# Moving three steps of a state-space mixer's hand-written pipeline: the input's scaling, the output's sum, and the weight split

## The chip, the cores and the metric

The kernel runs on one core of one Trainium2 chip. TensorE (PE) multiplies, VectorE (DVE) and ScalarE (ACT) work element by element, GpSimd (POOL) does the same and issues some of the DMAs, and SyncE (SP) issues the others. Each engine executes its own instructions in the order in which they are written, and semaphores hold them together. The metric is the device time of one execution in microseconds; 2144.06 us is the median of three runs of the kernel before (2140.28 to 2144.48).

## The reference

Two transformer-like blocks run one after the other on 512 tokens of 1024 features. The part that the change touches lies between them: the first block's final norm, then the mixer of the second block's first layer, cut here to what matters.

```python
h = rms_norm(h, final_norm_g)            # end of the first block: the x of the second
# second block, layer 0
hn = rms_norm_2(x, ssm_norm)
u = hn @ w_in                            # 1024 x 1024
# per chunk of 128 tokens, 64 groups of 16 channels, 64 complex states each:
#   bu = B_bar u ; x_t = A_bar x_{t-1} + bu_t ; y = Re(C x)
y = y + d_skip * u
g = gelu(y)
val, gate = split(g @ w_glu, 2)          # 1024 x 2048
x = x + val * sigmoid(gate)
# then the convolutional FFN of layer 0, attention, FFN of layer 1
```

## The kernel before

All matmuls are done in fp32 at three passes: a weight tile and an activation tile are each split into a high part and the rest, and PE sums hi by hi, hi by lo and lo by hi. The weights come as 308 **units** of 128 x 1024 numbers, in one numbered stream. For each unit SP loads `raw` (two buffers), ACT copies it into `w_hi` (`split_hi`, L418, with the instruction on L422), DVE subtracts to get `w_lo` (`split_lo`, L424, instruction on L426), and PE does 24 matmuls of 128 x 512 (L440). `split_ahead` (L429) splits the unit two behind the one that is being multiplied. `w_hi` and `w_lo` have four buffers each, and `split_lo` waits until `split_hi` of the same unit is done.

The mixer is a software pipeline written out by hand, with KT + 2 = 10 iterations over eight tiles m. Each engine has its own list for iteration i:

- **PE** (L2261 to L2270): the 24 matmuls of unit i of the input projection; `mixer_states_pe(i-1)` (L1326, its matmuls on L1335); `mixer_back_pe(i-2)` (L1339, matmuls on L1345 and L1347), which gives the mixer's output for tile i-2 in PSUM and waits for the states of that tile; `mixer_tables_pe(i)` (L1308, on L1314 and L1321), which waits for two tables that POOL loads from HBM (`ev` on L1297, `cp` on L1300).
- **DVE** (L2153 to L2175): `split_lo` of unit i+2; scaling of the projected tile into `st_u` (L2164); `mixer_scan_dve(i-1)` (L1408, with the scan on L1415); `mixer_out_dve(i-2)` (L1427, four instructions on L1430), which waits for `mixer_back_pe(i-2)` and raises `ys_ok`; `mixer_states_dve(i-1)` (L1419, six instructions on L1119 to L1125), which raises `xs_ok`; `mixer_lo_dve(i-3)` (L1433, on L1435).
- **ACT** (L2031 to L2043): ten small copies that spread `st_u` (L1370), the copies `v_l` and `t_l` (L1355, L1362), `split_hi` of unit i+3, and then `mixer_back_act(i-2)` (L1382): it waits for `ys_ok`, applies gelu (L1386), gathers the tile in ten small copies (L1391) and writes `a_hi` (L1394).
- **POOL** (L1919 to L1940): six of the spreading copies (L1376), the two table loads for tile i+1 after `xs_ok` of tile i-1, and six of the gathering copies (L1402).

After it the gated linear unit takes 16 weight units (`U_GLU`, 104 to 119). Its first unit waits tile by tile for `g_lo`, which `mixer_lo_dve` raises. In this loop DVE also does `final_form(m)` (L2145, instruction on L2147): it turns `h`, tile by tile, into the normed output of the first block, before `glu_dve(m)` (L1442) adds the mixer's result to it. `final_form` needs `rstd_f`, which is there from the mixer's iteration 0 on. The semaphore `h_fin` counts the tiles of `h` that are done; the first eight counts are `final_form`'s, the next eight come at the end of the second block's layer 0.

On POOL, behind the mixer's last gathering copies, `p_raw` is loaded, three sums of squares follow, and once `h_fin` has reached 16 the tables `spread2` and `onehot` are loaded, for the attention.

Of the kernel before, what the change touches and what calls it, by code (L numbers as in the profile page):

```python
# [16 lines left out]
KT = D // P  # L17
# [18 lines left out]
U_SSM = 96  # L36
# [88 lines left out]
def build(nc, A, out, ctx):  # L125
# [3 lines left out]
    def sem(name):  # L129
        return ctx.enter_context(nc.semaphore(name))  # L130
# [104 lines left out]
    with ExitStack() as c:  # L235
# [3 lines left out]
        spread2 = sb("spread2", [16, KT * P], F32, c)  # L239
# [30 lines left out]
    h_fin = sem("h_fin")  # L270
# [107 lines left out]
    tab_in = sem("tab_in")  # L378
# [50 lines left out]
    def split_ahead(e, u, split):  # L429
        if not (isinstance(u.i, int) and u.n() + 2 >= NU):  # L430
            split(e, u.ahead(2))
# [976 lines left out]
    def mixer_scan_dve(e, m):  # L1408
        e.wait_ge(v_mm, m + 1)
        z = [t2[:, k, 0:SEQ] for k in range(2)]  # L1410
        cmul(e, dve, z[0], z[1], rotation(m), (ps[:, 2, :], ps[:, 3, :]), T4(SEQ), -1)
        e.drain().then_inc(v_ev, 1)
        e.wait_ge(m4_ok, m + 2)
        for k in range(2):
            n = dve.did(e.tensor_tensor_scan(t0[:, k, 0:SEQ], m4[:, m % 2, :, :].rearrange("p q c -> p (q c)"),  # L1415
                                             t2[:, k, 0:SEQ], 0.0, ALU.mult, ALU.add))
        e.wait_ge(dve_did, n)

    def mixer_states_dve(e, m):  # L1419
        ge(e, y_mm, m)  # L1420
        q4 = lambda t: t.rearrange("p (q c) -> p q c", q=4)
        x = [x_s[:, k, :, 1:P + 1] for k in range(2)]
        cmul(e, dve, x[0], x[1], [q4(t) for t in rotation(m)], (q4(t0[:, 0, 0:SEQ]), q4(t0[:, 1, 0:SEQ])),
             [q4(t) for t in (t1[:, 0, 0:SEQ], t1[:, 1, 0:SEQ], t2[:, 0, 0:SEQ], t2[:, 1, 0:SEQ])])
        e.drain().then_inc(xs_ok, 1)
# [448 lines left out]
    @block.gpsimd  # L1874
    def _(e):
        e.memset(eps5[:, :], 1e-5).then_inc(consts_ok, 1)
        e.memset(eps6[:, :], 1e-6).then_inc(consts_ok, 1)
        e.memset(eps_o[:, :], 1e-6 / (1.0 - LAM) ** 2).then_inc(consts_ok, 1)
        e.memset(eps_f[:, :], 1e-11).then_inc(consts_ok, 1)
        e.memset(ones_e[:, :], 1e-6).then_inc(consts_ok, 1)  # L1880
        e.wait_ge(consts_ok, 5)
        for m in range(KT):
            e.wait_ge(h_in[m // 2], 16)
            if m:
                e.wait_ge(sq_ok, m)
            ge(e, stat_mm, m - 1)
            e.tensor_tensor(sq[:, m % 2, :], h[:, m, :], h[:, m, :], ALU.mult).then_inc(sq_ok, 1)
        e.wait_ge(sq_ok, 8)
        e.memset(v1[:, :, :, :, HD:HD + 1], 1.0).then_inc(consts_ok, 1)
        e.memset(v1m[:, :, :, :], 0.0).then_inc(consts_ok, 1)  # L1890
        e.wait_ge(consts_ok, 7)
        for hh in range(2):
            e.memset(v1m[32 * hh:32 * hh + META, :, hh, HD:HD + 1], 1.0).then_inc(consts_ok, 1)
        e.wait_ge(consts_ok, 9)
        system_pool(e)
        e.wait_ge(f_ok, 3)
        e.dma_start(fall, cum8[:, :]).then_inc(fall_out, 16)
        e.wait_ge(fall_out, 16)
        fall_load(e, 0)
        fall_load(e, 1)  # L1900
        e.dma_start(spread1[:, :], A["spread"][:, 0:SEQ]).then_inc(spread_in, 16)
        system_powers_pool(e)
        fall_load(e, 2)
        fall_load(e, 3)
        e.wait_ge(h1_lo, 4)
        e.dma_start(b_in_[:, :, :, :], A["ssm_bc"][:, 0:2, :, :]).then_inc(bc_in, 16)
        e.dma_start(c_raw[:, :, :, :], A["ssm_bc"][:, 2:4, :, :]).then_inc(bc_in, 16)
        for m in range(1, KT):
            sum_pool(e, 1, m)
        tables_pool(e)  # L1910
        tables_out(e)
        for m in range(8):
            matrices_pool(e, m)
        tables_stored(e)
        for m in range(2):
            ev_load(e, m)
            cp_load(e, m)
        for m in range(1, KT):
            sum_pool(e, 3, m)  # L1919
            sum_pool(e, 2, m)  # L1920
        e.memset(m4[:, :, :, 0:1], 0.0).then_inc(m4_ok, 1)
        e.wait_ge(m4_ok, 1)
        for m in range(KT):
            ge(e, ut_p, 6 * m)
            decay_pool(e, m)
            e.wait_ge(m4_ok, m + 2)
            e.wait_ge(unit_ev, U_SSM + m + 1)
            spread_pool(e, m)
            if m == 0:
                cp_load(e, 2)  # L1930
            if m and m < KT - 1:
                e.wait_ge(xs_ok, m)
                ev_load(e, m + 1)
                if m >= 2:
                    e.wait_ge(y_mm, m - 1)
                    cp_load(e, m + 1)
            if m >= 2:
                e.wait_ge(ut_p, 6 * m + 6)
                mixer_back_pool(e, m - 2)
        for m in (6, 7):  # L1940
            mixer_back_pool(e, m)
        e.wait_ge(g_lo, 8)
        e.dma_start(p_raw[:, :, :], A["pT"][:, 0, :, :]).then_inc(p_in, 16)
        for n in (4, 5, 6):
            for m in range(1, KT):
                sum_pool(e, n, m)
        e.wait_ge(h_fin, 16)
        e.dma_start(spread2[:, :], A["spread"]).then_inc(tab_in, 16)
        e.dma_start(onehot, A["onehot"]).then_inc(tab_in, 16)

        e.wait_ge(tab_ok, 2)
        e.dma_start(scratch, tab[0:8, :]).then_inc(tab_out, 16)
        e.wait_ge(tab_out, 16)
        bias_load(e, 0)
        for b in (1, 2):
            for m in range(KT):
                qk_pool(e, b, m)
        fence(e, 1)
        for p in range(1, 8):
            bias_load(e, p)  # L1960
        fence(e, 2)
        e.wait_ge(hn_lo, 8)
        e.dma_start(p_raw[:, :, :], A["pT"][:, 1, :, :]).then_inc(p_in, 16)
        for n in (7, 8):
            for m in range(1, KT):
                sum_pool(e, n, m)

    @block.scalar
    def _(e):
# [30 lines left out]
        for m in range(KT):  # L2000
            u = Unit(U_OUT1 + m)
# [14 lines left out]
        for s in range(16):  # L2016
            u = Unit(U_FF + 48 + s)
# [3 lines left out]
            else:  # L2021
                m = s - 8
# [4 lines left out]
                square_act(e, 3, m, vec("final_norm", m))  # L2027
                square_act(e, 2, m)

        split_ahead(e, Unit(U_SSM), split_hi)  # L2030
        for i in range(KT + 2):  # L2031
            if i < KT:
                u = Unit(U_SSM + i)
                if i == 0:
                    root_act(e, 3, eps_f)
                    root_act(e, 2, eps5)
                e.wait_ge(unit_ev, u.n(1))
                spread_act(e, i)
                mixer_front_act(e, i)
                if i + 1 < KT:  # L2040
                    split_ahead(e, u.ahead(1), split_hi)
            if i >= 2:
                mixer_back_act(e, i - 2)  # L2043
        for m in range(KT):
            u = Unit(U_GLU + 2 * m)
# [34 lines left out]
        for m in range(KT):  # L2080
            u = Unit(U_WO + m)
# [8 lines left out]
    def _(e):  # L2090
# [24 lines left out]
        for m in range(KT):  # L2115
            u = Unit(U_OUT1 + m)
# [28 lines left out]
        def final_form(m):  # L2145
            e.wait_ge(sq_ok, square_no(2, m))
            e.scalar_tensor_tensor(h[:, m, REAL], h[:, m, REAL], vec("final_norm", m), rstd_f[:, :],  # L2147
                                   ALU.mult, ALU.mult).then_inc(h_fin, 1)
# [4 lines left out]
        for i in range(KT + 2):  # L2153
            if i < KT:
                split_ahead(e, Unit(U_SSM + i), split_lo)
            if i == 0:
                root_dve(e, 3)
                e.wait_ge(pads_ok, 4)
            if i < KT:
                u = Unit(U_SSM + i)  # L2160
                e.wait_ge(unit_mm, u.n(1))
                ge(e, ut_a, 10 * (i - 1))
                ge(e, ut_p, 6 * (i - 1))
                e.tensor_tensor(st_u[:, i % 2, :], ps[:, i % 2, :], rstd[:, 0:SEQ], ALU.mult).then_inc(unit_ev, 1)  # L2164
            if i == 0:
                root_dve(e, 2)
            if 1 <= i <= KT:
                mixer_scan_dve(e, i - 1)
            if i >= 2:
                mixer_out_dve(e, i - 2)  # L2170
            if 1 <= i <= KT:
                mixer_states_dve(e, i - 1)
            if i >= 3:
                mixer_lo_dve(e, i - 3)
        mixer_lo_dve(e, 7)  # L2175
        for m in range(KT):
            u = Unit(U_GLU + 2 * m)
            split_ahead(e, u, split_lo)
            split_ahead(e, u.ahead(1), split_lo)
            if m == 0:  # L2180
                final_form(0)
            e.wait_ge(h_fin, m + 1)
            glu_dve(e, u, m)
            if m + 1 < KT:
                final_form(m + 1)
            if m:
                x_dve(e, 3, m - 1, "ffn_norm0")
        x_dve(e, 3, KT - 1, "ffn_norm0")
# [28 lines left out]
        for m in range(KT):  # L2217
            u = Unit(U_WO + m)
# [197 lines left out]
```

## Time and profile before

| | us |
|---|---|
| median of three runs | 2144.06 |
| lowest and highest run | 2140.28, 2144.48 |
| the profiled execution's own time | 2140.28 |
| its span in the trace | 2138.1 |
| PE busy in the span | 2039.1 (95%) |
| DVE, ACT, POOL busy | 1229.7, 814.6, 463.9 |

The span is the time from the first to the last event in the trace; it is 2.2 us shorter than the execution's own time. The busy times of the engines overlap. PE's 95% is an average over stages: most of the weight units run back to back on PE, while in the mixer, from about 672 to 812 us, all four engines take part in turns. "Granted clock" (PEclk in the views) is the share of TensorE's full clock of 2.4 GHz that it was granted in a stretch; its two levels are 1.2 and 2.4 GHz, so 0.50 is the low level and 1.00 the high one.

### The profile page before, as it was taken

How to read it: one execution, taken by the hardware profiler on the slowest of the kernel's cores; microseconds unless marked ns; L12 is line 12 of the kernel's file. 1: busy time of each engine (PE TensorE's matmuls, PEld its weight loads, DVE VectorE, ACT ScalarE, POOL GpSimd, SP SyncE). 2: the span in 40 equal slices, each digit the busy share in tenths (PEclk: the TensorE clock that was granted, in tenths of full speed). 3: DMA queues.
4: the chain of work that ended last, by engine and by line, in shares of the span. 5: the costliest groups of instructions: out<-in, count | busy, mean ns of one | idle time of the engine just before them, and what ended most of it. 6: DMA issues, size and time to landing. Idle time of an engine off the chain costs nothing.

```text
span 2138.1 us, 26620 instructions
## 1 busy us (share of the span) xinstructions
PE 2039.1 (95%) x9680; PEld 1621.2 (76%) x9680; DVE 1229.7 (58%) x1695; ACT 814.6 (38%) x1245; POOL 463.9 (22%) x626
## 2 busy tenths in 40 slices
PE   8999999999999879999999989999888999999988
PEld 8998688888887767877878877655664877877877
DVE  5445355556355994577375557533485577365555
ACT  4323232122135884344243235322364444243333
POOL 3200039998815451100000011011100100000010
PEclk9999699999999999999999999999897999999999
DMA  4221023264442322222223233212100222223222
GB/s 151 90 73 61 20 89 102 90 214 155 165 164 82 140 100 89 89 87 90 99 89 109 79 108 99 76 62 68 50 26 21 79 88 95 92 99 109 79 98 99
DMA packets 54866, 201.69 MB, mean 94 GB/s; under 512 B 6438, under 2 KB 6950, under 8 KB 53740
## 3 DMA queue, kind: packets, MB, share of 16 engines
q1 hardware_dynamic: 47132, 166.39, 23.3%
q0 software_dynamic: 7632, 33.91, 4.4%
q8 instruction: 67, 1.10, 0.2%
q14 instruction: 35, 0.29, 0.0%
HBM read 184.51 MB, written 15.77 MB: 94 GB/s over the span
## 4 chain that ended last, share of the span: by engine, by line
PE 87%; DVE 9%; ACT 1%; issue 1%; DMA 1%; POOLq 0%; POOL 0%; SPq 0%; DVEq 0%; ACTq 0%
PE ps L440 69%; PE ps L612 7%; PE ps L762 2%; PE ps L572 1%; PE ps L833 1%; PE ps L554 1%; DVE t L1779 1%; PE ps L1755 1%; DMA cp<-mix_cp 1%; PE ps L793 0%; PE ps L819 0%; DVE rstd L535 0%; DVE t L564 0%; PE ps L1746 0%; DVE pp L1595 0%
## 5 line engine op out<-in xcount | busy, mean ns | idle before, releaser
L440 PE MATMUL ps<-x_hi,w_hi 128*128 128x512 f32 x1280 | 512.3, 400 | 2.7 <-DVE w_lo L426 2.6
L440 PE MATMUL ps<-x_lo,w_hi 128*128 128x512 f32 x1280 | 507.6, 397 | 0.0
L440 PE MATMUL ps<-x_hi,w_lo 128*128 128x512 f32 x1280 | 505.4, 395 | 0.0
L426 DVE TENSOR_TENSOR w_lo<-raw,w_hi 128x1024 fp32r<-128x1024 f32 x308 | 401.1, 1305 | 175.2 <-ACT w_hi L422 174.8
L422 ACT ACTIVATE w_hi<-raw 128x1024 fp32r<-128x1024 f32 x308 | 321.7, 1048 | 215.5 <-DMA raw<-in_wstream 131.9
L440 PE MATMUL ps<-a_hi,w_hi 128*128 128x512 f32 x864 | 345.0, 399 | 10.8 <-DVE pp L1595 4.8
L440 PE MATMUL ps<-a_lo,w_hi 128*128 128x512 f32 x864 | 342.5, 396 | 0.0
L440 PE MATMUL ps<-a_hi,w_lo 128*128 128x512 f32 x864 | 342.4, 396 | 0.0
L440 PEld LDWEIGHTS ps<-x_hi,w_hi 128*128 128x128 f32 x1280 | 241.6, 189 | 84.0 <-issue 23.1
L440 PEld LDWEIGHTS ps<-x_hi,w_lo 128*128 128x128 f32 x1280 | 241.7, 189 | 55.5
L440 PEld LDWEIGHTS ps<-x_lo,w_hi 128*128 128x128 f32 x1280 | 241.4, 189 | 55.2 <-issue 1.2
L499 POOL TENSOR_TENSOR t<-t,sq 128x512 f32<-128x512 f32 x49 | 71.3, 1456 | 965.1 <-ACT sq L490 964.0
L440 PEld LDWEIGHTS ps<-a_hi,w_hi 128*128 128x128 f32 x864 | 163.6, 189 | 58.5 <-issue 7.1
L440 PEld LDWEIGHTS ps<-a_hi,w_lo 128*128 128x128 f32 x864 | 163.8, 190 | 38.7
L440 PEld LDWEIGHTS ps<-a_lo,w_hi 128*128 128x128 f32 x864 | 163.7, 190 | 38.4 <-issue 0.5
L1087 DVE TENSOR_TENSOR h<-h,ps 128x512 f32<-128x512 f32 x96 | 65.8, 685 | 193.4 <-PE ps L440 186.0
L1473 ACT ACTIVATE t<-t,vecs 128x512 f32<-128x512 f32 x88 | 71.8, 816 | 240.9 <-DVE t L1501 240.9
L1507 DVE SCALAR_TENSOR_TENSOR t<-t,vecs 128x512 f32<-128x512 f32 x88 | 66.2, 752 | 75.3 <-ACT t L1473 75.3
L1501 DVE TENSOR_TENSOR t<-ps,rstd 128x512 f32<-128x512 f32 x88 | 60.9, 692 | 79.2 <-PE ps L440 78.6
L514 ACT ACTIVATE x_hi<-h,vecs 128x512 fp32r<-128x512 f32 (+1 forms) x56 | 40.0, 722 | 112.7 <-DVE h L1087 100.3
L612 PE MATMUL ps<-x_hi,w_hi 128*128 128x264 f32 x384 | 80.1, 290 | 0.1
L612 PE MATMUL ps<-x_hi,w_lo 128*128 128x264 f32 x384 | 78.3, 285 | 0.0
(360 smaller groups left out, 2540.4 us busy)
## 6 DMA issues: line engine op xcount, KB each, us to landing
raw<-in_wstream SPq DMA_DIRECT2D x308, 512.0 KB, 3.3
ev<-mix_ev POOLq DMA_DIRECT2D x8, 1024.0 KB, 5.1
mix_cp<-c_p POOLq DMA_DIRECT2D x8, 640.0 KB, 3.4
cp<-mix_cp POOLq DMA_DIRECT2D x8, 640.0 KB, 6.7
mix_ev<-v_b POOLq DMA_DIRECT2D x8, 512.0 KB, 3.5
fall<-fall POOLq DMA_DIRECT2D x4, 544.0 KB, 5.4
h<-in_xT SPq DMA_DIRECT2D x4, 528.0 KB, 6.7
mix_ev<-e_r POOLq DMA_DIRECT2D x1, 2048.0 KB, 10.0
```

The lines of the kernel that those rows point to most:

```text
L422: e.activation(w_hi[:, u.slot, :], raw[:, u.c % 2, :], ACT.Copy).then_inc(hi_ok, 1)
L426: e.tensor_tensor(w_lo[:, u.slot, :], raw[:, u.c % 2, :], w_hi[:, u.slot, :], ALU.subtract)\
L440: last = e.matmul(ps[:, bank, :], wt[:, u.slot, w], x[:, k0 + k, 0:SEQ], start=(k == 0 and n == 0), stop=(k == kt - 1 and n == 2))
L499: e.tensor_tensor(SUM_AT[n], SUM_AT[n], sq[:, k % 2, 0:SEQ], ALU.add).then_inc(sum_ok, 1)
L514: e.activation(hi[:, m, 0:cols], src, ACT.Copy, scale=scale).then_inc(xhi_ok, 1)
L554: e.matmul(ps[0:16, 5, :], win[:, 32 * w + 15 - 2 * m:32 * w + 31 - 2 * m], sq[:, k % 2, 0:SEQ], start=(m == 0), stop=(m == 7)).then_inc(h ...
L612: last = e.matmul(ps[:, wide_bank(u, half), 0:HALF], wt[:, u.slot, w], x[:, k, half * HALF:(half + 1) * HALF], start=(k == 0 and n == 0), ...
L762: ins = e.matmul(ps[:, u.slot, :], wt[:, u.slot, w], x[:, k, :], start=(first and k == order[0] and n == 0), stop=(last and k == order[-1] ...
L1087: i = e.tensor_tensor(h[:, m, REAL], h[:, m, REAL], ps[:, u.slot, :], ALU.add)
L1473: e.activation(t1[:, s % 2, 0:SEQ], t0[:, s % 2, 2:SEQ + 2], ACT.Identity, bias=vec(f"ffn_b{layer}", c), scale=vec(f"ffn_w{layer}", 88 + c ...
L1501: e.tensor_tensor(t0[:, s % 2, 2:SEQ + 2], ps[:, u.slot, :], rstd[:, 0:SEQ], ALU.mult).then_inc(unit_ev, 1)
L1507: n = dve.did(e.scalar_tensor_tensor(y, t0[:, s % 2, 1:SEQ + 1], vec(f"ffn_w{layer}", 44 + c), y, ALU.mult, ALU.add))
```

## The change

It moves instructions and adds or removes none. There are four edits:

1. DVE does `final_form(i-1)` in the mixer's iteration i, right behind `mixer_states_dve(i-1)`, and no longer in the loop of the gated linear unit, where the wait for `h_fin` goes too.
2. DVE does `mixer_states_dve(i-1)` ahead of `mixer_out_dve(i-2)`.
3. ACT does its `split_hi` at the start of an iteration, and no longer between `mixer_front_act` and `mixer_back_act` of the iteration before; the unit is the same.
4. POOL issues the load of `spread2` ahead of that of `p_raw`, and not after the three sums of squares.

```diff
@@ gpsimd
         e.wait_ge(g_lo, 8)
+        e.dma_start(spread2[:, :], A["spread"]).then_inc(tab_in, 16)
         e.dma_start(p_raw[:, :, :], A["pT"][:, 0, :, :]).then_inc(p_in, 16)
...
         e.wait_ge(h_fin, 16)
-        e.dma_start(spread2[:, :], A["spread"]).then_inc(tab_in, 16)
         e.dma_start(onehot, A["onehot"]).then_inc(tab_in, 16)
@@ scalar
-        split_ahead(e, Unit(U_SSM), split_hi)
         for i in range(KT + 2):
             if i < KT:
                 u = Unit(U_SSM + i)
+                split_ahead(e, u, split_hi)
...
                 spread_act(e, i)
                 mixer_front_act(e, i)
-                if i + 1 < KT:
-                    split_ahead(e, u.ahead(1), split_hi)
             if i >= 2:
                 mixer_back_act(e, i - 2)
@@ vector
             if 1 <= i <= KT:
                 mixer_scan_dve(e, i - 1)
+                mixer_states_dve(e, i - 1)
+                final_form(i - 1)
             if i >= 2:
                 mixer_out_dve(e, i - 2)
-            if 1 <= i <= KT:
-                mixer_states_dve(e, i - 1)
             if i >= 3:
                 mixer_lo_dve(e, i - 3)
...
-            if m == 0:
-                final_form(0)
-            e.wait_ge(h_fin, m + 1)
             glu_dve(e, u, m)
-            if m + 1 < KT:
-                final_form(m + 1)
```

DVE's rows in the middle of the mixer, the end of one iteration and the start of the next (`x_s` is what `mixer_states_dve` writes, L1430 is `mixer_out_dve`, L1435 is `mixer_lo_dve`, L426 is `split_lo`; the line of `final_form` is L2145 in the new file):

```order
 L1415 SCALAR_TENSOR_TENSOR t<-m,t 128x512 x2
-L1430 SCALAR_TENSOR_TENSOR u_t<-u_t,vecs,ps 128x128 x4
 L1119 TENSOR_TENSOR t<-ev,t 128x512
 L1120 TENSOR_TENSOR t<-ev,t 128x512
@@ -501,7 +504,9 @@
 L1124 TENSOR_TENSOR x_s<-t 128x4x128
 L1125 TENSOR_TENSOR x_s<-t 128x4x128
+L2145 SCALAR_TENSOR_TENSOR h<-h,vecs,rstd_f 128x512
+L1430 SCALAR_TENSOR_TENSOR u_t<-u_t,vecs,ps 128x128 x4
 L1435 TENSOR_TENSOR a_lo<-sq,a_hi 128x512
 L426 TENSOR_TENSOR w_lo<-raw,w_hi 128x1024
```

The four instructions of L1430 moved from ahead of the six of the states to behind them, and one instruction of `final_form` came in between.

ACT's rows at the same place, the end of one iteration's front and the start of the next (L422 is `split_hi`, L1386 to L1394 are `mixer_back_act`, L1370 is the spreading of the next tile):

```order
 L1362 ACTIVATE t_l<-ps 32x4x32
-L422 ACTIVATE w_hi<-raw 128x1024 [waits unit_mm,raw_in1]
 L1386 ACTIVATE u_t<-u_t 128x512 [waits ys_ok]
 L1391 ACTIVATE sq<-u_t 32x128 [waits g_lo,ge_ok]
 L1391 ACTIVATE sq<-u_t 32x128 x9
 L1394 ACTIVATE a_hi<-sq 128x512 [waits un_p,un_a]
+L422 ACTIVATE w_hi<-raw 128x1024 [waits unit_mm,raw_in1]
 L1370 ACTIVATE u_t<-st_u 32x128 [waits unit_ev]
```

The copy that makes `w_hi` moved from ahead of gelu to behind `a_hi`. It moves so in five places, for units 101 to 105; for the first three units of the mixer's loop no `mixer_back_act` lies between the old place and the new one.

DVE's rows at the mixer's end and the start of the gated linear unit (L1444 and L1446 are `glu_dve`):

```order
 L1435 TENSOR_TENSOR a_lo<-sq,a_hi 128x512 x2
 L426 TENSOR_TENSOR w_lo<-raw,w_hi 128x1024 x2
-L2147 SCALAR_TENSOR_TENSOR h<-h,vecs,rstd_f 128x512
 L1444 TENSOR_TENSOR t<-ps,t 128x512
 L1446 TENSOR_TENSOR h<-h,t 128x512
-L2147 SCALAR_TENSOR_TENSOR h<-h,vecs,rstd_f 128x512
 L426 TENSOR_TENSOR w_lo<-raw,w_hi 128x1024 x2
```

`final_form` is gone from here, once ahead of the first tile and once behind each of the others.

## Rows read from the trace of the kernel before

**Rows 1.** A stretch: us, then busy of each engine, clock, DMA share, GB/s

```profile
713.00:812.00 99.00, 77.61 (x506) 68.16 (x505) 83.50 (x131) 83.46 (x180) 54.60 (x93) 0.93 0.29 113
```

**Rows 2.** DVE in order of time, the mixer: start us, us, instruction

```profile
712.12 1.23 DVE L426 TENSOR_TENSOR w_lo<-raw,w_hi 128x1024 fp32r<-128x1024 f32 x1
...
743.45 1.22 DVE L426 TENSOR_TENSOR w_lo<-raw,w_hi 128x1024 fp32r<-128x1024 f32 x1
...
752.01 1.12 DVE L1430 SCALAR_TENSOR_TENSOR u_t<-u_t,vecs,ps 128x128 f32<-128x128 f32 x4
753.05 0.69 DVE L1119 TENSOR_TENSOR t<-ev,t 128x512 f32<-128x512 f32 x1
...
757.01 0.69 DVE L1435 TENSOR_TENSOR a_lo<-sq,a_hi 128x512 fp32r<-128x512 f32 x1
757.62 1.22 DVE L426 TENSOR_TENSOR w_lo<-raw,w_hi 128x1024 fp32r<-128x1024 f32 x1
...
772.28 1.22 DVE L426 TENSOR_TENSOR w_lo<-raw,w_hi 128x1024 fp32r<-128x1024 f32 x1
...
797.03 0.78 DVE L1125 TENSOR_TENSOR x_s<-t 128x512 f32<-128x512 f32 x1
```

**Rows 3.** Who waited for whom, 670 to 812 us: total, times, longest

```profile
DVE w_lo L426 <- ACT w_hi L422: 5.5, 3, 5.0
...
PE ps L1321 <- DMA cp<-mix_cp: 4.5, 4, 1.6
...
ACT a_hi L1394 <- POOL sq L1402: 3.0, 3, 1.7
PE ps L1314 <- DMA ev<-mix_ev: 2.9, 4, 1.2
...
DVE t L1119 <- PE ps L1335: 2.0, 3, 1.1
...
DVE st_u L2164 <- PE ps L440: 1.3, 1, 1.3
```

**Rows 4.** DVE in order of time, in the gated linear unit

```profile
841.63 0.75 DVE L2147 SCALAR_TENSOR_TENSOR h<-h,vecs,rstd_f 128x512 f32<-128x512 f32 x1
842.29 0.75 DVE L520 SCALAR_TENSOR_TENSOR x_lo<-h,vecs,x_hi 128x512 fp32r<-128x512 f32 x1
```

**Rows 5.** ACT in order of time, an iteration and the mixer's end

```profile
739.49 1.06 ACT L422 ACTIVATE w_hi<-raw 128x1024 fp32r<-128x1024 f32 x1
...
804.12 0.63 ACT L1386 ACTIVATE u_t<-u_t 128x512 f32<-128x512 f32 x1 [3.57 <-DVE u_t L1430]
...
809.30 0.63 ACT L1394 ACTIVATE a_hi<-sq 128x512 fp32r<-128x512 f32 x1
809.83 1.99 ACT L422 ACTIVATE w_hi<-raw 128x1024 fp32r<-128x1024 f32 x2
```

**Rows 6.** DVE in order of time, the mixer's end

```profile
802.96 1.12 DVE L1430 SCALAR_TENSOR_TENSOR u_t<-u_t,vecs,ps 128x128 f32<-128x128 f32 x4 [4.33 <-PE ps L1347]
...
810.90 2.36 DVE L426 TENSOR_TENSOR w_lo<-raw,w_hi 128x1024 fp32r<-128x1024 f32 x2 [0.26 <-ACT w_hi L422]
```

**Rows 7.** The chain that ended last: start us, us, what

```profile
810.71 90.23 PE ps L440 x387
```

**Rows 8.** Stretches, columns as in rows 1

```profile
743.45:757.62 14.17, 11.97 (x79) 10.34 (x79) 13.79 (x22) 11.98 (x26) 9.31 (x16) 1.00 0.41 159
792.00:798.00 6.00, 0.05 (x1) 0.08 (x1) 5.79 (x12) 3.79 (x9) 3.13 (x3) 0.50 0.00 0
```

**Rows 9.** POOL in order of time: the last two groups of gathering copies

```profile
794.75 5.08 POOL L1402 COPY sq<-u_t 32x128 f32<-32x128 f32 x6 [6.44 <-issue]
804.87 2.71 POOL L1402 COPY sq<-u_t 32x128 f32<-32x128 f32 x6 [5.04 <-issue]
```

**Rows 10.** POOL's loads and their waiter: one line each, min/median/max ns

```profile
L1948 POOL DMA_DIRECT2D spread<-in_spread x1: 537/537/537, 1342.3 to 1342.3; - x1
...
L2283 PE MATMUL ps<-t,rel x2: 589/590/592, 1393.8 to 1394.3; 33*8 33x512 f32 x2
```

## The prediction, as it was recorded before the changed kernel ran

> **What bounds the kernel now.** I read the busy times first: PE is busy 95% of the span, and outside the mixer a weight unit follows the last one without a gap, so an edit pays or costs only where PE stands still. I then cut out the stretch of the mixer: from 713 to 812 us PE is busy 77.61 of 99 us, DVE 83.50 and ACT 83.46 [rows 1]. No engine is the bound alone; they run as a ring. DVE in order of time gives the ring's beat. One whole iteration goes from one `w_lo` to the next, 743.45 to 757.62, 14.17 us [rows 2], and in it DVE is busy 13.79 us, ACT 11.98, PE 11.97 [rows 8]. So in the steady state DVE is the bound, nearly without a gap. From the first `w_lo` that the change can reach, at 712.12, to the last, at 772.28, four iterations take 60.16 us, 15.04 each [rows 2]; the 0.9 us above 14.17 are waits of DVE for PE (2.0 and 1.3 us in total) and PE's for the tables `cp` and `ev` (4.5 and 2.9) [rows 3].
>
> The wait to look at is `w_lo` for `w_hi`: 5.5 us, of which one of 5.0 at the mixer's start [rows 3]. It is nearly free now, because ACT makes `w_hi` early: at 739.49 for the `w_lo` at 743.45 [rows 2, 5], ahead of gelu.
>
> **The change part by part.** Edit 3 alone looks harmless, and so does edit 2. Together they close a ring. I follow it in the new order. DVE ends iteration i with states, `final_form`, out. Out(i-2) raises `ys_ok`, on which ACT's gelu(i-2) waits. Behind gelu, in ACT's own queue, stand the ten gathers, `a_hi`, and only then the `w_hi` of unit i+3 of the mixer's stream. DVE starts iteration i+1 with the `w_lo` of just that unit. Between out and that `w_lo` DVE has only `a_lo`, about 0.61 us (757.01 to 757.62) [rows 2]. Before, out stood ahead of six instructions of the states, and `w_hi` did not stand behind gelu at all.
>
> What this stretch takes is measured in the trace, since at the mixer's end the same instructions already run in this order: out starts at 802.96 [rows 6], gelu at 804.12, `a_hi` at 809.30, `w_hi` at 809.83 [rows 5], `w_lo` at 810.90 [rows 6]. That is 810.90 - 802.96 = 7.94 us from out's start to the next `w_lo`.
>
> From `w_lo` to out's start in the new order: 743.45 to 752.01 is 8.56 up to the old place of out; out itself takes 753.05 - 752.01 = 1.04 and is now behind; states take 753.05 to 757.01, 3.96 [rows 2]; `final_form` takes 0.66, from its start to the next one's (841.63 to 842.29) [rows 4]. 8.56 + 3.96 + 0.66 = 13.18 us.
>
> New iteration: 13.18 + 7.94 = 21.12 us, in place of 15.04. DVE, while it waits, has everything else behind it: the scaling into `st_u`, on which ACT's and POOL's spreading waits, then PE's states. So nobody runs ahead.
>
> - First stall. Up to the `w_lo` at 712.12 only edits 1 and 2 act: two `final_form` (2 x 0.66) come in and one out (1.04) goes behind, so out(0) starts at 712.12 + 1.32 - 1.04 = 712.40, and `w_lo` of unit 101 at 712.40 + 7.94 = 720.34. Later by 8.22 us.
> - Four more iterations, to the `w_lo` of unit 105: 4 x 21.12 = 84.48 in place of 60.16, later by 24.32 us. PE's and DVE's small waits of today vanish in the long one.
> - The end. Iterations 8 and 9 have no unit to split. From the last `w_lo` (772.28) to the end of the last states (797.03 + 0.78 = 797.81) it is 25.53 us [rows 2]; one out fewer and one `final_form` more make it 25.15. After it, before: 12.90 us to the first PE row behind the last `a_lo` (810.71) [rows 7]. Now gelu(6) starts only after `final_form` and out, at + 0.66 + 0.1 (gap) + 1.16 (802.96 to 804.12), takes with its gathers and `a_hi` until + 5.81 (804.12 to 809.93), and gelu(7) behind it needs 6.59 (804.12 to 810.71) [rows 5 to 7]: 14.32 us. Together 1.42 - 0.38 = 1.04 us later.
>
> Sum: 8.22 + 24.32 + 1.04 = 33.58 us.
>
> What the edits bring in return. `final_form` leaves the gated linear unit, eight times 0.66 us of DVE; but there PE runs 90.23 us without a gap behind 810.71 [rows 7], so this is worth nothing, from 0 to the 5.3 us of DVE time if PE did wait for it somewhere. `xs_ok` comes about 1.04 us sooner in an iteration and with it POOL's loads; PE's waits for them, 7.4 us in all [rows 3], are shorter than the new stall and hidden in it: 0 here. Edit 4 puts one issue of 0.54 us ahead of the load of `p_raw` and takes it from ahead of `onehot`, where it was at 1342.3, while PE uses `onehot` at 1393.8 [rows 10]: 0, between -0.5 and +0.5.
>
> The dearest unknown is how long ACT's part of the stall is. It depends on POOL's six gathers: `a_hi` waited for them three times, 1.7 us at most [rows 3]. They took 5.08 us beside a busy DVE and 2.71 beside an idle one [rows 9]. In the new order DVE is idle then, so I take the value of the mixer's end. Bounds for the five stalls: from 5 x -0.6 (out's end to gelu and `w_hi` to `w_lo` hold semaphore gaps, and I allow as much as `a_lo`'s 0.61 for them) to 5 x +1.7, that is -3 to +8.5 us. A rule of the Trainium skill bears on it, in "SBUF — State Buffer", section "Who interferes with whom": a VectorE instruction with two SBUF inputs and a GpSimd instruction that reads SBUF keep each other out. By it the gathers beside an idle DVE take the short time, and the sum stays at 33.58; by rows 9's longer time it would be up to 42.1.
>
> Against its own execution of 2140.28 us the sum gives 2173.9. That execution was the fastest of the three; the median, 2144.06, is 3.8 above it, and with it the sum gives 2177.6. I take 2177.
>
> **The rivals.**
>
> *PE's clock becomes a second bound (slower still).* PE stood idle ahead of 798, and in 792 to 798 its granted clock was 0.50, the 1.2 GHz level; in the dense iteration it was 1.00, with 11.97 us busy [rows 8]. In a ring of 21.12 us PE has over 9 us of idle time per iteration, so it may fall each time. If all of PE's work ran at the low level it would need 2 x 11.97 = 23.9 us, which is 2.8 more than the ring: 5 x 2.8 = 14 us, 2191 in all. Against it: at 23.9 PE would have no idle time left, and a low clock in part of an iteration is covered by the 9 us. In "TensorE: Matmul & The Clock Gate", section "Part 1: The HAM clock gate", the Trainium skill says that the throttled state is the default and that activity releases it; by that rule a PE with gaps pays in every iteration, and this rival is the case in which it pays more than the slack.
>
> *POOL's gathers decide (slower still).* With the bound above, + 8.5: 2186.
>
> *Only DVE's extra work counts (about the same).* If the ring isn't closed, because ACT has its `w_hi` ready when DVE comes to it, the stall is nothing and only the eight `final_form` in a DVE-bound loop are left: + 5.3, less DVE's waits for PE of 3.3 that the earlier tables take away [rows 3], less about 1 at the end. That is + 1: 2145, not slower by what can be told. It decides if ACT's chain of gelu, gathers, `a_hi`, `w_hi` hides behind at least 7.3 us (7.94 - 0.61) of DVE's work between out and `w_lo`. For it: before the change there were 3.96 us of states there. Against it: now only `a_lo` is there, and both engines work in order.
>
> *The gated linear unit was secretly bound by DVE (faster).* Then 5.3 us come back against the third case: 2140. PE's 90.23 us without a gap speak against it.
>
> **How the numbers follow.** Forecast (the ring closes, 2177): 0.74, own range 2170 to 2186. Clock, 2191: 0.10. Gathers, 2186: 0.08. Extra work alone, 2145: 0.06. Faster, 2140: 0.02. The range of 8 in 10 takes in the forecast with its bounds (2140.28 + 33.58 - 3 = 2170.9 at the fast end), the gathers, and nearly all of the clock's case: 2169 to 2190. About 0.2%, 4.3 us, is what a measurement of this kernel can tell from no change. Slower 0.93, the same 0.05, faster 0.02.
>
> **What would show it.** In the changed kernel's list of waits, `w_lo` on `w_hi` should rise from 5.5 us to about 37 (five of 7.94 - 1.04 - 0.61 = 6.3 on top), and ACT's wait for out's `u_t` ahead of gelu should appear in the middle iterations. DVE's `w_lo` of units 101 to 105 should be 21.1 us apart, `final_form` right behind the last `x_s`, and the first gap-free PE stretch of the gated linear unit should begin at about 844 in place of 811 and still last 90 us. The forecast is wrong if the `w_lo` are less than 17 us apart; the clock's case holds if they are over 23 apart and PE's clock in those stretches is near 0.50 while DVE waits for PE. If the stretch behind the mixer shortens by more than 1 us, the worth of `final_form` there was misjudged.

## The result and the profile of the changed kernel

The changed kernel takes 2179.43 us (median of four runs, 2178.49 to 2179.73), the kernel before 2142.77 us beside it (2140.28 to 2144.48). The ratio is 1.0167, with a 95% interval of 1.0154 to 1.0179: 36.7 us slower. The forecast was 2177, range 2169 to 2190. The result lists 17 executions of the changed kernel in all, from 2173.99 to 2182.86 us, with a median of 2178.52.

First the stretches of the changed kernel (us, then busy of PE, PEld, DVE, ACT, POOL with counts, granted clock, DMA share, GB/s; PEld is PE's loading of weights, which overlaps its matmuls). The first four rows run from one `w_lo` to the next, from unit 101 to unit 105; the last row starts at the first matmul of the gated linear unit (GLU) that had waited for the last `a_lo`:

```profile
724.47:745.35 20.88, 13.56 (x78) 11.70 (x77) 14.24 (x23) 13.47 (x29) 7.06 (x15) 0.92 0.30 108
745.35:766.20 20.85, 15.98 (x88) 14.05 (x87) 14.23 (x22) 13.46 (x29) 7.05 (x15) 0.84 0.30 108
766.20:787.06 20.86, 16.29 (x91) 14.35 (x90) 14.24 (x23) 13.44 (x29) 7.05 (x15) 0.84 0.30 107
787.06:807.91 20.85, 16.09 (x92) 14.16 (x91) 14.24 (x23) 13.46 (x29) 7.06 (x15) 0.84 0.29 108
...
848.00:854.00 6.00, 6.00 (x14) 4.80 (x15) 2.36 (x2) 2.40 (x3) 1.04 (x2) 0.50 0.60 174
```

An iteration takes 20.86 us instead of the 14.17 of [rows 8], yet DVE is busy 14.24 us in it, where it was 13.79. Nothing became much slower; every engine now stands still for a part of each iteration. What each stood waiting for is in the list of waits of the same stretch, 670 to 860 us (who, for whom: us in total, times, longest):

```profile
POOL ev L1297 <- DVEq L1425: 43.4, 6, 7.2
DVE w_lo L426 <- ACT w_hi L422: 37.4, 8, 6.9
ACT u_t L1386 <- DVE u_t L1430: 35.3, 8, 6.8
...
PE ps L1345 <- DVE u_t L1430: 28.6, 6, 7.5
```

The first row is POOL's wait for `xs_ok`. The next two are the ring: DVE waits for ACT's weight copy 37.4 us, in place of the 5.5 in [rows 3], and ACT's gelu waits for DVE's out 35.3 us. The last row is a wait that the prediction did not name; it returns below.

One turn of the ring, DVE first, then ACT (start us, us, instruction, idle before it and its releaser):

```profile
745.35 1.22 DVE L426 TENSOR_TENSOR w_lo<-raw,w_hi 128x1024 fp32r<-128x1024 f32 x1 [6.26 <-ACT w_hi L422]
...
751.24 2.34 DVE L1415 TENSOR_TENSOR_SCAN t<-m,t 128x512 f32<-128x512 f32 x2
...
757.58 0.75 DVE L2145 SCALAR_TENSOR_TENSOR h<-h,vecs,rstd_f 128x512 f32<-128x512 f32 x1
758.25 1.11 DVE L1430 SCALAR_TENSOR_TENSOR u_t<-u_t,vecs,ps 128x128 f32<-128x128 f32 x4
759.28 0.68 DVE L1435 TENSOR_TENSOR a_lo<-sq,a_hi 128x512 fp32r<-128x512 f32 x1
766.20 1.23 DVE L426 TENSOR_TENSOR w_lo<-raw,w_hi 128x1024 fp32r<-128x1024 f32 x1 [6.24 <-ACT w_hi L422]
...
759.40 0.63 ACT L1386 ACTIVATE u_t<-u_t 128x512 f32<-128x512 f32 x1 [4.91 <-DVE u_t L1430]
760.06 4.50 ACT L1391 ACTIVATE sq<-u_t 32x128 f32<-32x128 f32 x10
764.59 0.63 ACT L1394 ACTIVATE a_hi<-sq 128x512 fp32r<-128x512 f32 x1
765.13 1.04 ACT L422 ACTIVATE w_hi<-raw 128x1024 fp32r<-128x1024 f32 x1
```

Read it as a circle. Out starts at 758.25, gelu at 759.40, the gathers end at 764.56, `w_hi` starts at 765.13, `w_lo` at 766.20: 7.95 us. From `w_lo` at 745.35 to out at 758.25: 12.90 us. The prediction had 7.94 and 13.18.

The terms of the sum against the two profiled executions:

| term | predicted | measured, from the traces |
|---|---|---|
| first stall (first `w_lo` to that of unit 101) | +8.22 | 33.81 - 25.52 = +8.29 |
| four iterations (`w_lo` of unit 101 to that of 105) | +24.32 | 83.44 - 60.16 = +23.28 |
| the end (last `w_lo` to the last `a_lo`'s waiter on PE) | +1.04 | 40.09 - 38.43 = +1.66 |
| the mixer | +33.58 | 157.34 - 124.11 = +33.23 |
| the gated linear unit's PE run | 0 | 93.33 - 90.23 = +3.10 |

"First `w_lo`" is the one with which the mixer begins, at 686.60 before and at 690.66 after. The profiled executions differ by 2181.64 - 2140.28 = 41.36 us; 4.06 us of it lie ahead of the mixer, where the two programs are the same, and 0.97 behind the gated linear unit. In all other traces of this study the first `w_lo` is at 688.37 to 690.35, so the execution of [rows 1 to 10] was an early one, and 33.23 + 3.10 = 36.3 us is what answers to the 36.7 us between the medians.

### The profile page after: what moved, and what is told of

Same layout as the page of the kernel before. It is cut to its first block, busy times and chain, and to the rows that moved or that the text cites. A ratio compares the mean times of both kernels' runs of the same rounds, so it can differ in the third digit from the quotient of the medians.

```text
span 2179.8 us, 26612 instructions
## 1 busy us (share of the span) xinstructions
PE 2060.7 (95%) x9680; PEld 1639.1 (75%) x9680; DVE 1228.5 (56%) x1695; ACT 814.5 (37%) x1245; POOL 452.2 (21%) x626
## 4 chain that ended last, share of the span: by engine, by line
PE 84%; DVE 10%; ACT 3%; issue 2%; DMA 1%; POOLq 0%; POOL 0%; SPq 0%; DVEq 0%; ACTq 0%
PE ps L440 67%; PE ps L612 6%; PE ps L762 2%; PE ps L572 1%; ACT sq L1391 1%; PE ps L833 1%; PE ps L554 1%; DVE t L1779 1%; PE ps L1755 1%; DVE t L1415 1%; PE ps L819 1%; DVE t L1119 0%; DVE rstd L535 0%; DVE t L564 0%; DVE t L1122 0%
## 5 line engine op out<-in xcount | busy, mean ns | idle before, releaser
L426 DVE TENSOR_TENSOR w_lo<-raw,w_hi 128x1024 fp32r<-128x1024 f32 x308 | 401.6, 1306 | 211.5 <-ACT w_hi L422 211.4
L422 ACT ACTIVATE w_hi<-raw 128x1024 fp32r<-128x1024 f32 x308 | 321.5, 1048 | 216.6 <-DMA raw<-in_wstream 134.0
```

The lines of the kernel that those rows point to most:

```text
L422: e.activation(w_hi[:, u.slot, :], raw[:, u.c % 2, :], ACT.Copy).then_inc(hi_ok, 1)
L426: e.tensor_tensor(w_lo[:, u.slot, :], raw[:, u.c % 2, :], w_hi[:, u.slot, :], ALU.subtract)\
```

## The experiments

Each was compared with the kernel before on the same chip. "Mixer" is the time from the mixer's first `w_lo` to the first GLU matmul that had waited for the last `a_lo`; it was 124.11 us before.

### Which edit makes the loss

**Edit 3 alone**: DVE's order and POOL's as before.

```diff
-        split_ahead(e, Unit(U_SSM), split_hi)
         for i in range(KT + 2):
             if i < KT:
                 u = Unit(U_SSM + i)
+                split_ahead(e, u, split_hi)
...
                 mixer_front_act(e, i)
-                if i + 1 < KT:
-                    split_ahead(e, u.ahead(1), split_hi)
```

> Edit 3 alone (ACT's weight copy behind gelu, gathers and a_hi; DVE's order as before). The ring theory: 7.94 us from out's start to the next w_lo still hold, but the six instructions of the states (3.96) and a_lo (0.61) lie in them, so an iteration is 8.56 + 7.94 = 16.5 us in place of 15.04: four of them +5.8, the first one +2.9, the end 0; +8.8 us, about 2151.5, and w_lo waits for w_hi about 2.3 us each time. Rival, that the place of the copy alone makes the loss: +30 or more, 2173. Rival, that the copy's place costs nothing as long as out comes early: 2143.

Measured: 2166.82 us beside 2143.73, ratio 1.0112 (1.0096 to 1.0127), +23 us; mixer 146.29, that is +22.2. Both the size in the theory (8.8) and the rivals (30 and 0) missed. The trace says why. DVE, ACT and POOL of one iteration:

```profile
749.14 1.12 DVE L1430 SCALAR_TENSOR_TENSOR u_t<-u_t,vecs,ps 128x128 f32<-128x128 f32 x4
...
754.14 0.69 DVE L1435 TENSOR_TENSOR a_lo<-sq,a_hi 128x512 fp32r<-128x512 f32 x1
759.86 1.23 DVE L426 TENSOR_TENSOR w_lo<-raw,w_hi 128x1024 fp32r<-128x1024 f32 x1 [5.03 <-ACT w_hi L422]
...
750.96 4.54 ACT L1391 ACTIVATE sq<-u_t 32x128 f32<-32x128 f32 x10
758.25 0.63 ACT L1394 ACTIVATE a_hi<-sq 128x512 fp32r<-128x512 f32 x1 [2.75 <-POOL sq L1402]
...
754.34 0.53 POOL L1297 DMA_DIRECT2D ev<-mix_ev  x1 [8.27 <-DVEq L1425]
754.87 0.53 POOL L1300 DMA_DIRECT2D cp<-mix_cp  x1
755.44 2.72 POOL L1402 COPY sq<-u_t 32x128 f32<-32x128 f32 x6
```

The path from out to `w_lo` is 10.72 us here, not 7.94. ACT ends its ten gathers at 755.50 and then waits 2.75 us for POOL's six, which started only at 755.44: in POOL's queue they stand behind the loads of `ev` and `cp`, and those behind the wait for the states (`xs_ok`). With out ahead of the states, the ring goes through the states and POOL. An iteration takes 18.98 us.

**That reading, tested**: the same kernel, with POOL's gathers ahead of its loads.

```diff
+            if m >= 2:
+                e.wait_ge(ut_p, 6 * m + 6)
+                mixer_back_pool(e, m - 2)
             if m and m < KT - 1:
                 e.wait_ge(xs_ok, m)
                 ev_load(e, m + 1)
...
-            if m >= 2:
-                e.wait_ge(ut_p, 6 * m + 6)
-                mixer_back_pool(e, m - 2)
```

> Edit 3 alone (which took 23 us, not 8.8), and POOL does its six gathers ahead of its wait for xs_ok and its two table loads. If the missing 14 us are POOL's gathers, which stand behind the wait for xs_ok in its queue, a_hi no longer waits for them (2.75 us each time), the iteration falls from 18.98 to 16.3 us, and the time to about 2156. Rival, that it is the late tables (PE waits 2.4 us for ev in that run): the loads are now later still, and the time stays at 2167 or more.

Measured: 2159.61 us beside 2145.23, ratio 1.0067 (1.0052 to 1.0081); mixer 136.96, 9.3 us less than with edit 3 alone. The tables come later than ever and the time falls, so the rival is out as the cause of the 23 us. The iteration is 17.1 us, not 16.3. POOL's six copies now take longer, beside a busy DVE:

```profile
763.60 4.52 POOL L1402 COPY sq<-u_t 32x128 f32<-32x128 f32 x6 [5.53 <-issue]
768.42 0.53 POOL L1297 DMA_DIRECT2D ev<-mix_ev  x1 [0.30 <-POOL sq L1402]
```

They took 2.72 us at the later place, where DVE stood idle. But of this ACT feels little: its `a_hi` waits 0.15 us for them. Most of the missing 0.8 us stands ahead of gelu, in PE's and ACT's rows of the same turn:

```profile
756.42 1.85 PE L1314 MATMUL ps<-ident,ev 128*128 128x128 f32 x8 [2.34 <-DMA ev<-mix_ev]
...
761.04 1.78 ACT L1362 ACTIVATE t_l<-ps 32x512 f32<-32x512 f32 x4 [0.69 <-PE ps L1321]
762.84 0.64 ACT L1386 ACTIVATE u_t<-u_t 128x512 f32<-128x512 f32 x1
...
768.21 0.63 ACT L1394 ACTIVATE a_hi<-sq 128x512 fp32r<-128x512 f32 x1 [0.15 <-POOL sq L1402]
```

Out starts at 761.13 and gelu 1.71 us later, where it was 1.15 us with edit 3 alone, because ACT is still at its `t_l` copies. These had waited for PE, and PE for `ev`; the eight matmuls behind that wait then took 1.85 us, where they took 1.09 in the kernel before. In the first turn (719.40 to 735.69) ACT's `t_l` is not late, and it takes 16.29 us, as expected. So the late tables, with PE's slower matmuls behind them, cost this kernel about 0.6 us in each later turn, though they are not what made the 23 us.

**Edits 2 and 3** (no `final_form` in the mixer).

```diff
# on DVE; on ACT as in edit 3 above
+            if 1 <= i <= KT:
+                mixer_states_dve(e, i - 1)
             if i >= 2:
                 mixer_out_dve(e, i - 2)
-            if 1 <= i <= KT:
-                mixer_states_dve(e, i - 1)
```

> Edits 2 and 3, final_form left in the gated linear unit. The ring theory: the ring closes as in the changed kernel, an iteration is 20.87 - 0.66 = 20.2 us; the first stall is 1.3 less, four iterations 2.6 less, the end 1.7 less: 5.6 us under the changed kernel, 2174. Rival, that edit 1 is a necessary part of the loss: under 2160.

Measured: 2175.86 us, ratio 1.0145 (1.0131 to 1.0159); mixer 151.50, 5.8 us under the changed kernel's 157.34, where 5.6 was expected. The medians lie only 3.6 us apart (2175.86 and 2179.43); the execution that was traced took 2170.07, and a second trace below shows a part of the rest. Its `w_lo` are 20.2 us apart. Edit 1 is not needed for the ring; it adds 0.66 us to each turn.

**Edits 1, 2 and 4**, with ACT's copy in its old place.

```diff
# the changed kernel, on ACT:
+        split_ahead(e, Unit(U_SSM), split_hi)
...
-                split_ahead(e, u, split_hi)
...
+                if i + 1 < KT:
+                    split_ahead(e, u.ahead(1), split_hi)
```

> Edits 1, 2 and 4, with ACT's weight copy back in its old place ahead of gelu. The ring theory: no wait for w_hi beyond the 5.0 us at the mixer's start; DVE's iteration is 14.17 + 0.66 = 14.83 in place of 15.04, the first two iterations cost 1.3, the end 1.0: +1 to +3 us, about 2145. Rival, that final_form and the later gelu are what costs: over 2160. Rival, that the low clock and not the stall makes a part of the loss: PE's clock in the middle iterations stays near 0.84 and the time is 2150 or more.

Measured: 2149.57 us, ratio 1.0029 (1.0018 to 1.0039), +5.8 us; mixer 127.87, +3.8. The ring is gone: the weight copy's place is worth 31 of the 37 us in this order. The rival with the low clock is out too, as the granted clock is 1.00 in all four middle iterations. But the rest is more than the 1 to 3 us expected. DVE's iteration is 15.3 us, not 14.83, which makes 1.8 us in four of them; the mixer's end is 1.46 us longer, not 1.0; and PE's run in the gated linear unit takes 91.77 us, not 90.23. One of the middle iterations, with columns as above:

```profile
731.21:746.48 15.27, 13.06 (x88) 11.35 (x88) 14.89 (x23) 13.53 (x30) 10.43 (x15) 1.00 0.39 150
```

**Edit 2 alone.** Its diff is the one on DVE above.

> Edit 2 alone (states ahead of out on DVE). xs_ok and with it POOL's table loads come 1.04 us sooner, DVE's iteration stays 14.17 us of work. If DVE's waits for PE in the mixer (3.3 us) come from late tables, they go: -3.5 us, the end about -0.3: 2139. If they come from elsewhere: 2143, within 2 us.

Measured: 2145.59 us, ratio 1.0005 (0.9996 to 1.0014): no difference that can be measured, and no gain of 3.5. DVE has no wait left in the middle iterations, and still they take 14.62 us (744.87 to 759.49) instead of 14.17; DVE is busy 14.24 us in them instead of 13.79, which is the whole difference. DVE's rows and POOL's of that iteration:

```profile
753.42 0.72 DVE L1119 TENSOR_TENSOR t<-ev,t 128x512 f32<-128x512 f32 x1
754.06 0.90 DVE L1120 TENSOR_TENSOR t<-ev,t 128x512 f32<-128x512 f32 x1
754.88 0.89 DVE L1121 TENSOR_TENSOR t<-ev,t 128x512 f32<-128x512 f32 x1
755.70 0.68 DVE L1122 TENSOR_TENSOR t<-ev,t 128x512 f32<-128x512 f32 x1
...
749.44 5.79 POOL L1376 COPY u_t<-st_u 32x128 f32<-32x128 f32 x6
```

The same instruction takes 0.69 us alone and 0.90 while POOL's copies run (they end at 755.23). Six copies take 5.79 us here and 3.26 in the changed kernel. What edit 2 saves in waits it pays back in this: its four iterations take 60.19 us, those of the kernel before 60.16. The Trainium skill has a rule for such a slowdown in "SBUF — State Buffer", section "Who interferes with whom": a VectorE instruction with two SBUF inputs and a GpSimd instruction that reads SBUF contend for a shared read interface. The rows agree in part. L1120 and L1121 read two SBUF tensors (`ev` and `t`) and take 0.2 us longer just while POOL copies. The same lines with `ps`, which is in PSUM, as one input take 0.68 us beside POOL's gathers. But L1119 takes only 0.72 us beside the copies, and `w_lo`, which reads two SBUF tensors as well, takes 1.22 us beside the first of POOL's gathers and 1.22 or 1.23 us alone; in the kernel with POOL's gathers first it takes 1.37 us beside another of POOL's copies.

The mixer's end is 1.05 us longer with edit 2 alone, where 0.3 less was expected. The wait behind it is told below, with the forecast's term for the end.

### How long the ring is

**The changed kernel with the weight copy between gelu and the gathers.**

```diff
# inside mixer_back_act(m), right behind gelu
+        if between:
+            between()        # split_ahead of the unit that stood behind a_hi
```

The copies for the first three units stay at the start of the iteration. Out is L1432 in this file.

> The changed kernel with ACT's weight copy moved from behind a_hi to right behind gelu, ahead of the ten gathers. The ring theory: from out's start to the next w_lo only gelu and the copy are left, about 2.9 us in place of 7.98, so an iteration is 12.9 + 2.9 = 15.8 us; five stalls are 5.1 shorter each: 25 us under the changed kernel, about 2154. Rival, that the loss comes from what is late behind gelu (gathers, spreading, states): the time stays over 2170.

Measured: 2151.47 us, ratio 1.0030 (1.0018 to 1.0042); mixer 131.83, 25.5 us under the changed kernel's, where 25 was expected. An iteration is 15.96 us:

```profile
750.29 1.22 DVE L426 TENSOR_TENSOR w_lo<-raw,w_hi 128x1024 fp32r<-128x1024 f32 x1 [1.04 <-ACT w_hi L422]
763.49 1.11 DVE L1432 SCALAR_TENSOR_TENSOR u_t<-u_t,vecs,ps 128x128 f32<-128x128 f32 x4
766.25 1.23 DVE L426 TENSOR_TENSOR w_lo<-raw,w_hi 128x1024 fp32r<-128x1024 f32 x1 [1.04 <-ACT w_hi L422]
```

Out to `w_lo` is 2.76 us, 5.2 less than in the changed kernel, and that, five times, is 26 us. Counted from out, gelu is as late as in the changed kernel (1.15 us) and the ten gathers end even later (7.16 us in place of 6.31), so their lateness is not the loss; the copy's place in ACT's queue is.

### Do late tables bound the kernel before?

**POOL's `cp` load ahead of the wait for the states**, in the kernel before.

```diff
+            if 2 <= m < KT - 1:
+                e.wait_ge(y_mm, m - 1)
+                cp_load(e, m + 1)
             if m and m < KT - 1:
                 e.wait_ge(xs_ok, m)
                 ev_load(e, m + 1)
-                if m >= 2:
-                    e.wait_ge(y_mm, m - 1)
-                    cp_load(e, m + 1)
```

> The kernel before, with POOL's load of cp (three buffers) issued ahead of its wait for xs_ok. If PE's waits for the tables (7.4 us) are what makes DVE wait (3.3 us) in the kernel before, both go and it gains 2 to 3 us: 2141. If DVE's own work sets the iteration, nothing measurable: 2143.7 within 1.

Measured: 2143.86 beside 2145.23 us, ratio 0.9991 (0.9980 to 1.0002); mixer 122.62, 1.5 us less than in the first trace of the kernel before. Half of the hoped gain is in the trace, and the time doesn't tell it from none. The edit did not take the late tables away. PE waits for `cp` no more (it was 4.5 us), but 6.6 us for `ev`, which stays behind `xs_ok`, where it was 2.9. Even so the middle iterations were 14.16 us each, with no wait of DVE in them: DVE's work sets them, and the late `ev` costs nothing there.

### Where the last 3 us are

**Second traces** of the changed kernel, the kernel before, edits 2 and 3, and edits 1, 2 and 4.

> The changed kernel once more, for a second trace. If the 3.1 us that the gated linear unit took longer in the first trace (93.33 in place of 90.23, granted clock 0.78 at its start) belong to the new order, they come again. If they are chance, it is between 90.2 and 93.3.

> The kernel before once more, for a second trace of the gated linear unit's start. If its PE run takes 90.2 to 90.6 us and starts at a granted clock of 1.00 again, the slow start (about 93 us) belongs to the changed order; if it shows 91.7 or more, the start's clock is chance of the execution.

> Edits 2 and 3 once more. Its median was 5.8 us above its traced execution. If the slow start of the gated linear unit is chance, this trace shows it and has 3 us more there than the 90.23 of the first. If it belongs to final_form in the mixer (edit 1), it is 90.23 again.

> Edits 1, 2 and 4 once more. First trace: mixer 127.87 us from the first w_lo, gated linear unit 91.77. The mixer should be the same within 0.3; the gated linear unit, if its start's clock is chance, anywhere from 90.2 to 93.3.

The second executions took 2179.68 us (changed, median of two), 2142.21 (before), 2176.01 (edits 2 and 3) and 2150.00 (edits 1, 2 and 4; these three are single ones). Measured (mixer, then the PE run of the gated linear unit, in us, first and second trace):

| kernel | mixer | gated linear unit |
|---|---|---|
| before | 124.11, 123.98 | 90.23, 90.57 |
| changed | 157.34, 157.31 | 93.33, 92.94 |
| edits 2 and 3 | 151.50, 152.09 | 90.23, 92.96 |
| edits 1, 2, 4 | 127.87, 128.03 | 91.77, 91.75 |

The mixer repeats within 0.6 us. The gated linear unit doesn't: edits 2 and 3 show 90.23 in one execution and 92.96 in the next, with the same program. The single traces of edit 3 alone and of edit 2 alone have 90.23 and 90.57, and the early `cp` load, with DVE's order as before, 91.75. So neither the changed order nor `final_form` is needed for a slow start. In both traces the changed kernel was near 93 and the kernel before near 90.5, and by what was expected of the kernel before's second trace that would speak for the changed order; the two executions of edits 2 and 3 speak for chance. The slow start was seen at its full size only after long mixers, but two traces each don't show that the changed order brings it on; this stays open. What it is, the stretch rows show: the last ten us ahead of the run and its first six, first edits 2 and 3 in the fast execution, then in the slow one:

```profile
830.55:840.55 10.00, 7.10 (x34) 5.83 (x33) 2.42 (x6) 9.14 (x20) 3.00 (x8) 0.92 0.01 2
840.55:846.55 6.00, 6.00 (x26) 4.90 (x27) 3.02 (x3) 2.40 (x3) 0.53 (x1) 1.00 0.56 184
...
832.07:842.07 10.00, 7.26 (x32) 5.92 (x31) 2.42 (x6) 8.64 (x19) 2.53 (x7) 0.84 0.00 0
842.07:848.07 6.00, 6.00 (x14) 4.75 (x15) 3.02 (x3) 2.40 (x3) 0.53 (x1) 0.50 0.58 176
```

26 matmuls at a granted clock of 1.00, against 14 at 0.50, as in the row 848.00:854.00 of the changed kernel above. Six us at half speed are three us lost. PE had stood still 2.90 us before the one and 2.74 us before the other. What differs ahead of it is the clock in the mixer's last ten us: 0.84 in all three executions with a full slow start (both of the changed kernel and this one), and 0.89 or more in all the others. The rows don't show why the clock rose later in some.

## Why the prediction was right, and where it missed

**The size.** 2177 against 2179.43 is nearer than the sum deserves. The sum of 33.58 us was 3.1 us short of the measured 36.7, which is what PE's run in the gated linear unit took longer in the trace, while the base of 2144.06, a median of three, was 1.3 us above the median of four. In the mixer's term, 33.58 against 33.23, two misses of opposite signs (DVE's part and the end, below) partly cancel.

**The ring.** Right. It closes where it was said to: [rows 5, 6] had the whole path from out to `w_lo` (7.94 us) once, at the mixer's end, and the changed kernel shows 7.95 in its middle. Moving the copy back takes the ring away, and moving it 5.2 us up in the queue takes 28 us off the time.

**Edit 3 alone.** The prediction called it harmless without the other edits. It wasn't: alone it costs 23 us, since the copy behind gelu and the gathers waits, through POOL's queue, for the states. The ring doesn't need edit 2; edit 2 takes it off POOL and makes it 1.2 us a turn longer.

**DVE's part of the turn, 13.18.** It measured 12.90. The durations came from an iteration of [rows 2] in which POOL's copies ran beside DVE's. In the changed kernel POOL is done earlier; the two scans take 2.34 us instead of 2.51 (in the trace of before, 749.47) and L1124 takes 0.69 instead of 0.82. This made the four iterations 1.04 us cheaper than forecast. 0.07 us more came with the first stall.

**The end, +1.04.** A step that failed. It put PE's last `mixer_back_pe` right behind the last states. But that step also waits for `ys_ok` of the tile before, because all tiles use one PSUM bank (L1342), and with out moved behind the states and `final_form`, this wait became the later one:

```profile
832.82 0.75 DVE L2145 SCALAR_TENSOR_TENSOR h<-h,vecs,rstd_f 128x512 f32<-128x512 f32 x1
833.49 1.12 DVE L1430 SCALAR_TENSOR_TENSOR u_t<-u_t,vecs,ps 128x128 f32<-128x128 f32 x4
840.25 1.12 DVE L1430 SCALAR_TENSOR_TENSOR u_t<-u_t,vecs,ps 128x128 f32<-128x128 f32 x4 [5.05 <-PE ps L1347]
...
834.75 0.77 PE L1345 MATMUL ps<-u_t,t_l 128*128 128x128 f32 x2 [7.50 <-DVE u_t L1430]
```

PE starts 1.9 us after the start of `final_form`, and out(7) comes at 840.25; gelu(7) follows it, at 841.41, 0.94 us after ACT was free. The end measured +1.66: DVE comes to the end of its last states 0.77 us sooner (24.76 us in place of 25.53), PE starts 2.08 us behind them in place of 0.14, and its work up to out takes 5.50 us in place of 5.01, at the low clock for longer. The same wait makes the end longer with edit 2 alone (+1.05), where PE waits 9.01 us for out. In the ring the same wait is there each time and costs nothing, since PE has time to spare.

**PE's clock as a bound of the ring.** Not so, as forecast: in the middle iterations the granted clock was 0.84 and PE busy 16 us of 20.86, and DVE never waited for PE there; the period is the sum of the ring's own parts. The rule that the prediction cited (the Trainium skill, "TensorE: Matmul & The Clock Gate", section "Part 1: The HAM clock gate": throttled by default, released by activity) is seen in PE's busy time, 15.98 us for 88 matmuls against 13.06 for 88 at a clock of 1.00 with edits 1, 2 and 4, and not in the ring's time. The rival's price was worked out too low. Its 11.97 us of [rows 8] are 79 matmuls, as PE's work of that turn lay partly outside the stretch; with 13.06 us PE would need 26.1 us at the low level, 5.0 more than the ring in place of 2.8, and PE's idle time in the ring was 4.9 us, not over 9.

**The gated linear unit, 0.** `final_form`'s leaving was worth nothing, as said. But the prediction also had its PE run last 90 us as before, and it lasted 93.3 and 92.9. What PE's clock could do behind the mixer was not weighed; only in it.

**The tables.** The value 0 for the earlier `xs_ok` holds here; PE's waits for `cp` and `ev` shrink to 1.1 and 1.0 us. The argument that without the ring they would give back 3.3 us (in the rival "only DVE's extra work") was wrong in size: edit 2 alone gave nothing, and edits 1, 2 and 4 cost 5.8 us where the rival had 1. What was missing in the iterations is that DVE's work itself gets slower when POOL's copies fall beside it; the rest is the longer end and the gated linear unit's start.

**Edit 4.** What it is worth is not shown, since it was not run alone.

The parts do not add up one by one: edit 3 alone 23 us, edits 1, 2 and 4 together 6, all four 37. Each order of DVE closes another ring with the moved copy: one through POOL (18.98 us a turn) and one through ACT alone (20.2, and 20.86 with `final_form`).

## What to carry to other kernels

Before you move an instruction behind one that waits, in a queue that works in order, look at who waits for the moved instruction. Follow that engine back to the wait that now stands ahead. If the wait ends only after that engine has used what the moved instruction gave it one round before, the two queues form a ring, and the period is the sum around it, whatever the busy shares say. Each engine's queue on the way counts, the DMA issues in front of a copy too, and so does each buffer's wait that used to be early. Follow the ring for each part of a change alone as well: here one part alone cost 23 us. The price of the ring could be read here before the change from one place in the trace where the same instructions already ran one after the other, the drain of the mixer's pipeline.

## What the runs showed of the hardware

- VectorE's instructions with two SBUF inputs and GpSimd's copies can slow each other: 0.69 to 0.90 us for one, and 2.72 to 4.52 us for six gathers, by what runs beside them. Not each one beside a copy is slowed (L1119 took 0.72 us, `w_lo` 1.22 us beside a gather and alone). With edit 2 alone four iterations of the mixer lost through it what they had gained in waits.
- The same program entered a dense PE stage at either clock level after nearly the same idle time: 26 or 14 matmuls in the first six us, 90.23 or 92.96 us for the stage. Four other executions, of three kernels, lay between, with a clock of 0.72 in the first six us and 91.8 us for the stage.
- On POOL, copies were late by what stood ahead of them and not by their own length: behind a wait and two DMA issues of 0.53 us they started 4.5 us after ACT's gathers, ACT waited 2.75 us for them, and putting them first took 9.3 us off the mixer.
